# The first block of a two-layer fp32 network: heads of the weights multiplied ahead of their rests, the input in eight pieces

## The edit

Four things are changed, all at the opening.

- In bc 0, a unit's 24 matmuls run in three groups over its two row tiles: head by head, head by rest of the input, rest by head. Each group waits only for what it reads.
- The input is fetched in eight pieces of two row tiles (five pieces before), and each piece is split one step ahead of its unit on ScalarE and VectorE.
- All three buffers for split units are open from the start, but while bc 0 runs a step lists only its own unit (`ready <= u`). The two spare buffers y1 and z1 open at dt, and no longer at bc 1.
- VectorE evicts the step sizes one step later (a `yield` ahead), and TensorE's warm-up has 11 matmuls, and no longer 14.

```diff
-X_PARTS = ((0, 2), (2, 4), (4, 8), (8, 12), (12, 16))
...
-        extra = {"y1": (first["bc", 1], last["z", 7] + 1), "z1": (first["bc", 1], last["z", 6] + 1),
+        extra = {"y1": (first["dt", 0], last["z", 7] + 1), "z1": (first["dt", 0], last["z", 6] + 1),
...
-        free = [(0, None)]
+        free = [(0, None), (1, None), (2, None)]
...
-            if 0 < u < 3:
-                free.insert(0, (u, None))
...
-            while ready < len(self.units):
+            while ready < len(self.units) and (u > last["bc", 0] or ready <= u):
...
         def turn_in():                                   # SyncE
             fetch(0)
-            for i, (k, z) in enumerate(X_PARTS):
-                if i > 0:
-                    e.dma_start(XS[:, k:z, :], A["x_turned"][:, k:z, :]).then_inc(*landed(x_parts[i], "x", i))
-                    if i < NR:
-                        fetch(i)
+            for i in range(1, 8):
+                k = 2 * i
+                e.dma_start(XS[:, k:k + 2, :], A["x_turned"][:, k:k + 2, :]).then_inc(*landed(x_parts[i], "x", i))
+                if i < NR:
+                    fetch(i)
+                elif i < 7:
+                    yield
...
-            if u == 0:
-                e.wait_ge(*on("rest", 0, 0))
-            elif part != 1:
+            if part != 1 and b != ("bc", 0):
                 e.wait_ge(*on("rest", u))
...
+            if b == ("bc", 0):
+                first_block(u, kts, wh, wl)
+                return
             for j, k in enumerate(kts):
-                if u == 0 and j == 1:
-                    e.wait_ge(*on("rest", 0))
-                if name == "bc" and i == 0 and k % 2 == 0:
-                    e.wait_ge(*on("xt", k))
...
+        def first_block(u, kts, wh, wl):
+
+            def terms(w, j, k, q, start, stop):
+                for f in range(4):
+                    last = mm(G[:, f // 2, (f % 2) * T:(f % 2 + 1) * T], w[:, j, f * P:(f + 1) * P], AA[:, k, q, :],
+                              start and f % 2 == 0, stop)
+                return last
+
+            e.wait_ge(*on("xt_h", kts[0]))
+            for j, k in enumerate(kts):
+                e.wait_ge(*(on("cast", 0, 0) if u + j == 0 else on("cast", u)))
+                terms(wh, j, k, 0, k == 0, False)
+            e.wait_ge(*on("xt", kts[0]))
+            for j, k in enumerate(kts):
+                terms(wh, j, k, 1, False, False)
+            for j, k in enumerate(kts):
+                e.wait_ge(*(on("rest", 0, 0) if u + j == 0 else on("rest", u)))
+                last = terms(wl, j, k, 0, False, k == 15)
+            last.then_inc(*up(unit_done, "unit", u))
...
-            for _ in range(14):
+            for _ in range(11):
                 mm(M[:, 3, 0:P], ident[:, :], ident[:, :], True, True)
...
         def turn_in():                                   # ScalarE; VectorE's turn_in likewise
...
                 head(AA[:, k:k + 2, 0, :], XS[:, k:k + 2, :], "xt_h", k)
-                if k % 4 == 2 or k == 0:
-                    yield
-            yield
+                yield
...
         def dt_task():                                   # VectorE
...
+            yield
             e.wait_ge(*done(b))
```

More of the change, by code:

```diff
@@ L216, in program @@
     pool_made = signal("pool_done")
-    x_parts = [signal(f"x{i}_landed") for i in range(5)]
+    x_parts = [signal(f"x{i}_landed") for i in range(8)]
     raw_here = [signal(f"raw{i}_landed") for i in range(NR)]
@@ L1096, in turn_in @@
         def turn_in():
-            k, z = X_PARTS[0]
-            e.dma_start(XS[:, k:z, :], A["x_turned"][:, k:z, :]).then_inc(*landed(x_parts[0], "x", 0))
+            e.dma_start(XS[:, 0:2, :], A["x_turned"][:, 0:2, :]).then_inc(*landed(x_parts[0], "x", 0))
             for k in range(0, 16, 2):
-                e.wait_ge(*on("x", (0, 1, 2, 2, 3, 3, 4, 4)[k // 2]))
+                e.wait_ge(*on("x", k // 2))
                 head(AA[:, k:k + 2, 0, :], XS[:, k:k + 2, :], "xt_h", k)
-                if k % 4 == 2 or k == 0:
-                    yield
-            yield
+                yield
         def conv_bc(i):
```

## The program it belongs to

```python
proj = x @ w_in                       # x: 256 x 2048, w_in: 2048 x 10304
z, xbc, dt = jnp.split(proj, [4096, 4096 + 6144], -1)
xbc = jax.nn.silu(causal_depthwise_conv(xbc, conv_w, conv_b))
xs, bm, cm = jnp.split(xbc, [4096, 4096 + 1024], -1)
dt = jax.nn.softplus(dt + dt_bias)    # 64 step sizes per token
```

## The kernel as it stood

| what | value |
|---|---|
| median of 3 runs | 2423.49 us (2423.23 to 2424.59) |
| the profiled execution, its own time | 2423.12 us |
| its span in the profile | 2421.9 us |
| TensorE matmuls busy | 2410.3 us, 100% of the span |
| TensorE weight loads busy | 2333.9 us, 96% |
| VectorE busy | 1571.3 us, 65% |
| ScalarE busy | 1242.8 us, 51% |
| HBM read | 451.64 MB, 188 GB/s over the span |
| granted TensorE clock | 0.999 |
| idle of TensorE (PE) before the matmuls G<-AA,W of 256 columns | 2.7 us, of which 1.6 us behind VectorE's rests |

### Profiler output for the unedited kernel

How to read it: one execution, slowest core, us unless ns; L and a number is a source line. 1 busy time by engine, 2 the same in 40 slices (tenths; PEclk the granted TensorE clock), 3 DMA queues, 4 the chain that set the end, 5 groups by cost and what they waited for, 6 DMA issues and landing times.

```text
span 2421.9 us, 45332 instructions
## 1 busy us (share of the span) xinstructions
PE 2410.3 (100%) x19568; PEld 2333.9 (96%) x19568; DVE 1571.3 (65%) x2105; ACT 1242.8 (51%) x1427; POOL 89.6 (4%) x68
## 2 busy tenths in 40 slices
PE   9999999999999999999999999999999999999998
PEld 9999999999999999999988899999999999999998
DVE  6778888865577766665575556656655555555556
ACT  5446665654364565554464445445444445455463
POOL 0001000100031000000000000000000000000002
PEclk9999999999999999999999999999999999999999
DMA  7666666657755655547757666666655576655645
GB/s 249 198 194 186 207 189 187 184 185 247 233 165 165 192 166 149 161 151 242 223 192 240 196 197 195 193 185 196 183 190 188 189 237 206 183 172 175 190 158 183
DMA packets 262969, 467.37 MB, mean 193 GB/s; under 512 B 16433, under 2 KB 66161, under 8 KB 260849
## 3 DMA queue, kind: packets, MB, share of 16 engines
q1 hardware_dynamic: 262624, 464.21, 62.2%
q10 hardware_dynamic: 144, 0.26, 0.0%
HBM read 451.64 MB, written 4.26 MB: 188 GB/s over the span
## 4 chain that ended last, share of the span: by engine, by line
PE 97%; DVE 1%; DMA 1%; ACT 1%; issue 0%; ACTq 0%
PE G L676 91%; PE M L676 5%; PE M L689 1%; DMA RAW<-in_ssd_w_in 1%; DVE W L1521 0%; DVE BT L1550 0%; DVE W2m L1521 0%; DVE W0m L1521 0%; DVE E L1606 0%; ACT W0m L1088 0%; DVE E L1647 0%; DVE SZ L1677 0%; DVE E L1608 0%; DVE BT L1543 0%; DVE W L1512 0%
## 5 line engine op out<-in xcount | busy, mean ns | idle before, releaser
L676 PE MATMUL G<-AA,W 128*128 128x256 f32 x7892 | 935.5, 277 | 2.7 <-DVE W L1521 1.6
L676 PEld LDWEIGHTS G<-AA,W 128*128 128x128 f32 x7892 | 913.1, 188 | 8.2 <-issue 3.8
L1521 DVE TENSOR_TENSOR W<-RAW,W 128x1024 fp32r<-128x1024 f32 (+1 forms) x443 | 553.0, 1250 | 359.1 <-ACT W L1088 358.0
L1088 ACT CAST W<-RAW 128x1024 fp32r<-128x1024 f32 (+1 forms) x443 | 461.4, 1047 | 453.1 <-PE G L676 438.8
L676 PE MATMUL G<-AA,WY 128*128 128x256 f32 x2508 | 304.2, 277 | 0.0
L676 PEld LDWEIGHTS G<-AA,WY 128*128 128x128 f32 x2508 | 293.0, 188 | 1.7 <-issue 1.4
L1521 DVE TENSOR_TENSOR WY<-RAW,WY 128x1024 fp32r<-128x1024 f32 (+1 forms) x112 | 140.9, 1260 | 72.9 <-ACT WY L1088 72.8
L676 PE MATMUL G<-W0m,YY 128*128 128x256 f32 x1512 | 183.7, 276 | 0.4 <-DVE W0m L1521 0.2
L676 PE MATMUL G<-W1m,YY 128*128 128x256 f32 x1512 | 182.9, 276 | 0.1
L676 PE MATMUL G<-W,YY 128*128 128x512 f32 x792 | 181.3, 389 | 0.0
L676 PE MATMUL G<-W2m,YY 128*128 128x256 f32 x1488 | 180.4, 276 | 0.0
(11 more groups left out here) (304 smaller groups left out, 2389.8 us busy)
## 6 DMA issues: line engine op xcount, KB each, us to landing
RAW<-in_a_w_in SPq DMA_DIRECT2D x192, 512.0 KB, 4.0
RAW<-in_ssd_w_in SPq DMA_DIRECT2D x160, 512.0 KB, 4.5
RAW<-in_b_w_in SPq DMA_DIRECT2D x128, 512.0 KB, 4.2
RAW<-in_dsa_w_in SPq DMA_DIRECT2D x72, 512.0 KB, 3.7
RAW<-in_ssd_w_out SPq DMA_DIRECT2D x64, 512.0 KB, 4.8
RAW<-in_dsa_w_out SPq DMA_DIRECT2D x64, 512.0 KB, 4.4
RAW<-in_a_w_out SPq DMA_DIRECT2D x64, 512.0 KB, 3.7
RAW<-in_b_w_out SPq DMA_DIRECT2D x32, 512.0 KB, 4.1
```

What stands on the lines that cost most here:

```text
L676: return e.matmul(o, l, r, start=start, stop=stop, skip_group_check=True)
L1088: e.copy(wh[:, 0:n], RAW[:, v % NR, 0:n]).then_inc(*up(cast_done, "cast", v))
L1521: e.tensor_tensor(wl[:, 0:n], RAW[:, v % NR, 0:n], wh[:, 0:n].bitcast(F), ALU.subtract).then_inc(*up(rest_done, "rest", v))
```

## Expected

TensorE was taken to bound the kernel, busy nearly the whole span. The terms -2.3 + 3.4 - 1.3 = -0.2 us gave 2423.3 us, 8 times in 10 between 2421.0 and 2425.8 us.

## Timing with the edit

The edit hardly moved the run time (+0.15%).

The changed kernel takes 2427.22 us (median of 22 runs, 2425.39 to 2428.88), the kernel before 2423.50 us (22 runs, 2422.88 to 2424.59). The ratio is 1.0015, with a 95% interval of 1.0009 to 1.0021: 3.7 us slower. The runs also lie wider apart, 3.5 us against 1.7. The profiled execution is the fastest of them, 2425.39 us, with a span of 2424.1 us against 2421.9.

A forecast was written before the change was run, and what follows sets the result against it.

The forecast's parts named there:

- bc 0 sooner: Opening block: unit 1 starts near 9.4 us, 0.114 us a matmul, so bc 0 ends near 28.7 us, 2.3 us earlier.
- The gap ahead of dt: Behind bc 0, TensorE waits for the copy (1.02 us), convolution (1.38), dt's rest (0.69) and semaphores: 3.4 us added.
- The stalls saved: With bc 1's rests early, the 1.04 us stall at 41.52 us and 0.3 us ahead of bc 1 go: 1.3 us.
- the forecast's sum for this place: TensorE's opening, first 50 us: -2.3 + 3.4 - 1.3 = -0.2 us.
- Everything behind 50 us stays: After the opening: the change moves only idle time of the first 50 us, so nothing later changes.
- The low clock: Behind bc 0: 3.4 us idle halves TensorE's pace for some 4 us, costing 2 us, 2425.5 us; no separate chance given.

## Afterwards

### Why the prediction was wrong

**The main cause.** The kernel got slower because TensorE, which runs its program in order, stands at four small transposes of the step sizes until VectorE's scan of them ends. That scan ended at 49.3 us before, ahead of TensorE's coming at 52.6, and ends at 55.9 us after. In three traces with that late scan the transposes start at 55.9 to 56.1 us, though TensorE comes to them at 52.0 us in one and at 55.0 in another. With these transposes moved two units further on in TensorE's program, and nothing else, the changed kernel took 2423.9 us and not 2427.4, level with the 2423.6 us of the kernel before. With VectorE's eviction of the step sizes put back to its old step, and nothing else, it took 2423.4 us. Two things make the scan late: that eviction, one step later, and the split of dt, which now comes behind bc 0; with the split of dt alone put back it took 2424.4 us.

**bc 0 sooner: right.** The forecast was an end of the block near 28.7 us, from heads that need no rest and a pace of 0.114 us a matmul. It ended at 28.8, with 192 matmuls in one piece.

**The gap ahead of dt: right in size.** Forecast were 3.4 us for the copy, the first convolution step and dt's rest, since dt is split only after bc 0. Measured were 3.1 us. **The stalls saved: right.** The two later stalls, 1.04 us and 0.3 us, are gone. With the eviction in its old step, and the clock at 1.00 through the gap in the profile, TensorE reached the transposes at 52.09 us, 0.5 us sooner than before (52.63); the forecast's sum for this place was 0.2 us sooner.

**"Everything behind 50 us stays": the step that failed.** The forecast added up 2.3 us saved in bc 0, 3.4 us lost in the gap and 1.3 us of stalls saved, as if TensorE's position at 50 us carried through to the end. The wait at the transposes stood in it at nothing, without a reason. In the fastest execution of the changed kernel, 2425.4 us, the transposes start 3.35 us later than before. The gap delays dt's matmuls and VectorE's steps behind it, and the step sizes are evicted a step later: taken alone, undoing the gap brings the scan's end from 55.9 to 52.6 us, undoing the later eviction brings it to 50.3, undoing both to 47.3. So the gap put some 3.1 to 3.3 us on the chain and the later eviction 5.4 to 5.6 us, 8.7 together. Net of the earlier bc 0 the scan moved by 6.6 us; TensorE had 3.3 us of slack at the transposes before, and the other 3.3 us are what they moved. The prediction did not name this chain, though the later eviction stands in the diff.

**The term near 500 us: missed as well.** In all seven traces of kernels with the change the same stretch of TensorE's work near 500 us takes 34.05 us (34.04 in two of them), and 35.08 before. So 1.0 us is won behind 50 us. There the kernel before waits for VectorE's rest of a unit in buffer W0m, and each of the others holds the unit at that place in a buffer WY; the change opens spare buffers sooner. That this is the reason was not tested.

**The low clock: the rival that was named, rightly seen and wrongly placed.** The prediction had a slower end by which the idle stretch behind bc 0 sends TensorE to half its pace for some 4 us and costs 2 us. The changed kernel has two traces. In the one of 2425.4 us it did: granted clock 0.50 for 6.0 us, 2.8 us lost. But there it was hidden, since TensorE came 3 us later to the transposes and waited 1.0 us and not 3.8. In the other, of 2428.0 us, the clock held through that same gap and fell in the longer wait at the transposes, with 2.6 us more in all. With the gap filled by 12 warm-up matmuls the clock held through it in the profile, the wait at the transposes was 3.9 us, and the kernel took 2428.1 us: no gain.

**What the gap is worth when the chain no longer hides it.** With the eviction in its old step, listing dt ahead of bc 0's end took the time from 2423.4 to 2418.9 us. That is 4.5 us. In the two profiles, with the clock at 1.00 in both, the transposes moved by 2.8 us (52.09 to 49.26); the rest is put down to the low clock in other executions, which no trace of that kernel shows. On the kernel with the late eviction the same edit gave 3.0 us (2427.4 to 2424.4): there TensorE still waited 3.4 us at the transposes, and gained only what the scan did, 3.3 us.

**The range.** The forecast of 2421.0 to 2425.8 us missed the median, 2427.2 us, by 1.4 us. A direct sum of the faster trace closes without the clock: transposes 3.35 us later, 1.0 us back near 500 us, and 2.2 us in the span. In the slower trace the transposes are 3.26 us later and some 2.3 us go to the low clock behind them, less the same 1.0 us: 4.6 us, near the 4.8 us by which its span is longer.

The kernel with both costs undone, the later eviction and the late split of dt, shows what the rest of the change gains: 4.7 us (ratio 0.9980, 0.9971 to 0.9989). In its profile 3.4 us of this stand at the transposes, from bc 0's sooner end and the stalls that are gone, and 1.0 us near 500 us. What each part gives, the groups of heads, the eight pieces, the buffers, the shorter warm-up, was not separated.

### What to carry to other kernels

When a block is pulled forward, follow every side chain that its queues also carry, to the place where the bounding engine's in-order program picks its result up; a small operation there holds up all that stands behind it. Moving an instruction one step later in a queue can cost more than that step's work: here one `yield` put the scan 5.6 us later, 2.9 us for the work that the eviction went behind and 2.7 us between eviction and scan, where two rests now wait for casts stuck behind table loads. And a stall that is filled or removed shows its worth only when the next wait on the same engine is not set by something else: here the gap's filling gained nothing while the wait at the transposes stood behind it.

### What the runs showed of the hardware

The clock fell or held after the same idle time. TensorE was idle for 3.1 us behind bc 0 in four traces with that gap. In two of them the matmuls behind it ran at a granted clock of 0.50 for some 6 us, and in two at 1.00 up to the transposes. Here is one in which it fell:

```profile
28.77:31.87 3.10, 0.00 (x0) 0.82 0.00 0
31.88:37.60 5.72, 5.72 (x27) 0.50 0.80 260
```

These rows are of the kernel with the later transposes; the rows of the kernel without the later eviction, idle for the same 3.10 us, stand at 1.00 in the gap and behind it. With three waits of 3.4 to 3.9 us at the transposes there are seven such idle stretches in the eight traces. The clock fell in five of them or within 2 us behind, and nowhere else up to the last matmul; the idle 1.02 us ahead of the transposes did not bring it. With dt listed ahead the clock was still 1.00 for 1.5 us behind a wait of 3.4 us, and fell only while TensorE was working again:

```profile
49.26:52.65 3.39, 0.00 (x1) 1.00 0.57 158
52.66:54.20 1.54, 1.54 (x13) 1.00 0.76 270
54.30:57.50 3.20, 3.20 (x18) 0.52 0.79 234
```

The Trainium skill, in "TensorE: Matmul & The Clock Gate", section "What's actually happening", says that the gate follows how busy the engine has lately been, between 1.2 and 2.4 GHz, and that its timing does not begin with the kernel. The traces agree: they have two levels, 0.50 and 1.00, and the same 3.1 us of idle time with either outcome.

A gap like this can show as a wider spread. The kernel with both costs undone ran within 1.3 us, and with the gap put back ahead of dt within 3.5 us. It need not: with the transposes moved later the same gap was there, and the runs lay within 1.7 us. Why that kernel was steadier stays open.

A table load of ScalarE between two functions cost its own length and no more here. ScalarE's timeline of the kernel after shows one function, the load and the next function:

```profile
46.57 0.42 ACT L1138 ACTIVATE YT<-YT 64x256 f32<-64x256 f32 x1 [4.06 <-DVE YT L1591]
47.01 1.28 ACT L1140 ACT_TABLE_LOAD   x1
48.30 0.42 ACT L1140 ACTIVATE YT<-YT 64x256 f32<-64x256 f32 x1
```

From the end of the one at 46.99 us to the start of the other it is 1.31 us. The Trainium skill, in "ScalarE: Activation LUTs", section "What ACT_TABLE_LOAD costs", gives 1283 ns for the load and adds a drain of 1380 ns to every switch. The trace agrees on the load, 1.28 us, and does not show the drain; the measurement decides.
